# Interleaving the first two column blocks of a later layer in a two-layer mixer kernel

## The diff under test

In layers after the first, the first two blocks (windows 2 and 4) are taken in turns: tiles 0, 1, 2 of the first, tiles 0, 1, 2 of the second, tiles 3, 4 of the first, tiles 3, 4 of the second. All other blocks keep their order. Since the tile before is then not always the one just computed, GpSimd now saves each pooling tile's last 16 columns in a small buffer, `utail`, and copies them from there in front of the next. The first two blocks' weights are loaded at the start; the load for block `bi + 2` is issued when the last tile of block `bi` has been added. There are still two weight slots. The generators stay tied to the same tiles, (block, tile) by (block, tile); `load_wout` stays at the second block's first tile.

```diff
+        utail = sb("utail", [128, 4, 16], F32)
...
+        r_utail = [Res(f"utail{g}") for g in range(4)]
...
-            if prev is None:
+            if i == 0:
                 P.add("pool", lambda e: e.memset(G[g_u][:, 0:16], 0.0), writes=[r_Gh[g_u]])
             else:
-                P.add("pool", lambda e: e.tensor_copy(out=G[g_u][:, 0:16], in_=G[prev][:, W:GW]),
-                      reads=[r_G[prev]], writes=[r_Gh[g_u]])
+                P.add("pool", lambda e: e.tensor_copy(out=G[g_u][:, 0:16], in_=utail[:, g, :]),
+                      reads=[r_utail[g]], writes=[r_Gh[g_u]])
+            if i < NT - 1:
+                P.add("pool", lambda e: e.tensor_copy(out=utail[:, g, :], in_=G[g_u][:, W:GW]),
+                      reads=[r_G[g_u]], writes=[r_utail[g]])
...
-        slots = {0: load_win(layers[0], SC_ORDER[0])}
+        order = []
+        for bi, (li, pos) in enumerate(blocks):
+            if li > 0 and pos == 0:
+                order += [(bi, 0), (bi, 1), (bi, 2), (bi + 1, 0), (bi + 1, 1), (bi + 1, 2),
+                          (bi, 3), (bi, 4), (bi + 1, 3), (bi + 1, 4)]
+            elif li > 0 and pos == 1:
+                continue
+            else:
+                order += [(bi, i) for i in range(NT)]
+
+        def load_blk(bi):
+            bli, bpos = blocks[bi]
+            return load_win(layers[bli], SC_ORDER[bpos])
+
+        slots = {0: load_blk(0)}
+        if len(blocks) > 1:
+            slots[1] = load_blk(1)
         deferred = []
         carry = []
-        for bi, (li, pos) in enumerate(blocks):
+        prevs = {}
+        done = {}
+        for (bi, i) in order:
+            li, pos = blocks[bi]
             l = layers[li]
             sc = SC_ORDER[pos]
-            if bi + 1 < len(blocks):
-                nli, npos = blocks[bi + 1]
-                slots[bi + 1] = load_win(layers[nli], SC_ORDER[npos])
-            if pos == 1:
+            if pos == 1 and i == 0:
                 load_wout(l)
             slot = slots[bi]
-            prev = None
-            for i in range(NT):
-                if li == 0 and pos == 0:
-                    if i == 0:
-                        for t in (0, 1, 2):
-                            prenorm_tile(l, t)
-                    if i == 2:
-                        for t in range(3, NT):
-                            prenorm_tile(l, t)
-                pn_gens = [prenorm_gen(layers[pli], t) for (pli, t) in pn_at.get((li, pos, i), [])]
-                run = deferred[:]
-                deferred.clear()
-                gens = []
-                ret = [None]
-                if sc < 4:
-                    gens.append(step_A(l, sc, i, slot, prev, ret))
-                else:
-                    def do_B(sc=sc, i=i, slot=slot, prev=prev, ret=ret, l=l):
-                        ret[0] = step_B(l, sc - 4, i, slot, prev, deferred)
-                    gens.append(one_shot(do_B))
-                if pos == 7 and i >= 1:
-                    gens.append(phase_B_tile(l, i - 1, li == nL - 1))
-                if pos == 0 and li > 0 and i == 0:
-                    gens.append(phase_B_tile(layers[li - 1], NT - 1, False))
-                carry = interleave(carry + gens + pn_gens, cycles=4)
-                prev = ret[0]
-                for fn in run:
-                    fn()
+            prev = prevs.get(bi)
+            if li == 0 and pos == 0:
+                if i == 0:
+                    for t in (0, 1, 2):
+                        prenorm_tile(l, t)
+                if i == 2:
+                    for t in range(3, NT):
+                        prenorm_tile(l, t)
+            pn_gens = [prenorm_gen(layers[pli], t) for (pli, t) in pn_at.get((li, pos, i), [])]
+            run = deferred[:]
+            deferred.clear()
+            gens = []
+            ret = [None]
+            if sc < 4:
+                gens.append(step_A(l, sc, i, slot, prev, ret))
+            else:
+                def do_B(sc=sc, i=i, slot=slot, prev=prev, ret=ret, l=l):
+                    ret[0] = step_B(l, sc - 4, i, slot, prev, deferred)
+                gens.append(one_shot(do_B))
+            if pos == 7 and i >= 1:
+                gens.append(phase_B_tile(l, i - 1, li == nL - 1))
+            if pos == 0 and li > 0 and i == 0:
+                gens.append(phase_B_tile(layers[li - 1], NT - 1, False))
+            carry = interleave(carry + gens + pn_gens, cycles=4)
+            prevs[bi] = ret[0]
+            for fn in run:
+                fn()
+            done[bi] = done.get(bi, 0) + 1
+            if done[bi] == NT and bi + 2 < len(blocks):
+                slots[bi + 2] = load_blk(bi + 2)
         for fn in deferred:
             fn()
         deferred.clear()
```

## The computation

```python
for l in range(DEPTH):                       # DEPTH = 2, D_MODEL = 1024
    hn = rmsnorm(x, pre_norm[l])
    proj = jnp.einsum('bsd,dc->bsc', hn, w_in[l])
    b_a, c_a, h_a, z_a = (proj[..., i*A:(i+1)*A] for i in range(4))      # A = 512
    u_b, z_b = proj[..., 4*A:4*A+P], proj[..., 4*A+P:]                   # P = 512
    y_a = b_a * causal_depthwise_conv3(c_a * h_a, conv_w[l], conv_b[l])
    y_a = y_a * jax.nn.silu(z_a)
    # trailing mean over windows 2, 4, 8, 16 (one per channel group), minus u, then a 128x128 map
    y_b = multiscale_pool(u_b, w_pool[l], pool_scale[l]) * jax.nn.silu(z_b)
    out = jnp.einsum('bsc,cd->bsd', jnp.concatenate([y_a, y_b], -1), w_out[l])
    x = x + rmsnorm(out, post_norm[l])
```

## Baseline

| | |
|---|---|
| time, median of two | 606.69 us (605.72 to 607.66) |
| profiled execution | 606.07 us, span of its slowest core 604.5 us |
| TensorE busy | 516.4 us, 85% of the span |
| VectorE, ScalarE, GpSimd busy | 57%, 45%, 14% |
| matmuls begun in 285 to 300, 300 to 315 us | 78, 65 |
| in 315 to 330, 330 to 345, 345 to 360 us | 25, 41, 54 |
| granted clock, 315 to 330, 330 to 345, 345 to 360 us | 0.77, 0.66, 0.89 |
| VectorE busy in these three (of 15 us) | 12.67, 10.57, 9.34 |

### Its profile

One profiled execution on the slowest core, in us unless ns is written; L12 is line 12 of the kernel. 1 busy time (PEld: TensorE's weight loads), 2 busy tenths in 40 slices (PEclk: granted clock), 3 DMA queues, 4 the chain that ended last, 5 costly groups with the idle time before them and its releaser, 6 DMA issues.

```text
span 604.5 us, 9280 instructions; the slowest of 8 cores (600.2 to 604.5 us)
## 1 busy us (share of the span) xinstructions
PE 516.4 (85%) x2760; PEld 270.3 (45%) x2760; DVE 343.3 (57%) x592; ACT 269.2 (45%) x505; POOL 85.2 (14%) x149
## 2 busy tenths in 40 slices
PE   0466999799999989999984689989999989999980
PEld 0122555355555545455431245445555545544540
DVE  0354878854444405457769768885344341654666
ACT  0647333232332335787875723223323225566651
POOL 2000221112232200000100012111322220000003
PEclk9996999999999989999996789999999999999996
DMA  8970194240404110000200039413040300211323
GB/s 197 236 223 2 22 159 60 40 71 1 71 1 70 12 25 1 0 2 2 35 2 0 1 44 166 68 23 51 1 70 9 62 2 2 98 64 66 115 112 114
DMA packets 30929, 34.74 MB, mean 57 GB/s; under 512 B 2080, under 2 KB 28832, under 8 KB 30880
## 3 DMA queue, kind: packets, MB, share of 16 engines
q0 software_dynamic: 19776, 17.04, 19.7%
q1 hardware_dynamic: 11104, 17.11, 8.7%
HBM read 42.67 MB, written 8.52 MB: 85 GB/s over the span
## 4 chain that ended last, share of the span: by engine, by line
PE 64%; DVE 15%; issue 6%; ACT 6%; DMA 5%; POOL 2%; DVEq 0%; SPq 0%; ACTq 0%; POOLq 0%
PE bank L323 45%; PE bank L442 14%; DMA x_sb<-xT 5%; DVE g L400 4%; DVE xs_sb L277 4%; DVE bt L468 2%; PE bank L452 2%; DVE x_sb L473 2%; POOL y_sb L369 1%; PE bank L264 1%; ACT g L353 1%; PE bank L301 1%; PE bank L422 1%; DVE g L366 1%; ACT sq L450 1%
## 5 line engine op out<-in xcount | busy, mean ns | idle before, releaser
L323 PE MATMUL bank<-xs_sb,win 128*128 128x416 bf16 x1920 | 357.0, 344 | 10.7 <-DVE xs_sb L277 9.7
L323 PEld LDWEIGHTS bank<-xs_sb,win 128*128 128x128 bf16 x1920 | 189.1, 99 | 165.3 <-issue 21.8
L442 PE MATMUL bank<-y_sb,wout 128*128 128x416 bf16 x640 | 125.6, 342 | 9.8 <-POOL g L347 7.9
L442 PEld LDWEIGHTS bank<-y_sb,wout 128*128 128x128 bf16 x640 | 62.5, 99 | 62.0 <-issue 15.0
L369 POOL TENSOR_TENSOR y_sb<-g 128x416 bf16<-128x416 f32 x40 | 42.6, 1064 | 290.7 <-DVE g L366 287.8
L356 DVE SCALAR_TENSOR_TENSOR g<-g,par_sb 128x416 f32<-128x416 f32 x40 | 26.1, 652 | 99.5 <-ACT g L353 95.6
L277 DVE SCALAR_TENSOR_TENSOR xs_sb<-x_sb,par_sb,g 128x416 bf16<-128x416 f32 x80 | 46.3, 647 | 40.4 <-ACT g L254 40.4
L400 DVE TENSOR_TENSOR g<-g 128x416 f32<-128x416 f32 (+4 forms) x100 | 59.5, 595 | 16.0 <-ACT g L384 6.3
L468 DVE SCALAR_TENSOR_TENSOR bt<-ob,par_sb,bl 128x416 f32<-128x416 f32 x80 | 51.4, 646 | 26.9 <-ACT bl L464 26.9
L448 ACT ACTIVATE ob<-bank 128x416 f32<-128x416 f32 x80 | 41.4, 517 | 55.8 <-PE bank L442 42.6
L351 ACT ACTIVATE g<-bank 128x416 f32<-128x416 f32 x40 | 20.7, 517 | 77.5 <-PE bank L323 72.6
(11 more groups left out here) (34 smaller groups left out, 248.3 us busy)
## 6 DMA issues: line engine op xcount, KB each, us to landing
x_sb<-xT SPq DMA_DIRECT2D x5, 1664.0 KB, 25.6
oT<-x_sb SPq DMA_DIRECT2D x40, 208.0 KB, 2.0
win<-w_in POOLq DMA_DIRECT2D x8, 1024.0 KB, 9.4
win<-w_in POOLq DMA_DIRECT2D x8, 512.0 KB, 8.1
wout<-w_out POOLq DMA_DIRECT2D x2, 2048.0 KB, 20.2
wpool<-w_pool POOLq DMA_DIRECT2D x2, 128.0 KB, 15.7
par_sb<-par SPq DMA_DIRECT2D x1, 68.5 KB, 2.1
```

Of the source, the lines that this page charges most:

```text
L323: ins = e.matmul(banks[b][:, 0:W], lhsT=win_sb[slot][:, k, q * 128:(q + 1) * 128], rhs=xs_sb[:, k, tcols(i)], start=(k == 0), stop=(k == K ...
L442: ins = e.matmul(banks[b][:, 0:W], lhsT=wout_sb[:, k, m * 128:(m + 1) * 128], rhs=y_sb[:, k, tcols(i)], start=(k == 0), stop=(k == KC - 1))
```

## Timing with the edit

Run time stayed within half a per cent, down by 0.47%.

With the change the kernel takes 603.68 us (median of 12; before, measured beside it, 606.81 us): ratio 0.9953, 95% interval 0.9937 to 0.9969. By the ratio that is 2.9 us less (1.9 to 3.8); the two medians are 3.1 us apart. The profiled execution took 604.53 us.

The account below looks back on a forecast made before the run. Bound by TensorE (85% busy), except at the layer hand-over, where it waits for VectorE. Gain 5.6 us less 2.9 us of waiting for weights leaves 2.7: 606.7 - 2.7 = 604.0 us, range 600.5 to 607.3.

Parts of the forecast that it names:

- The filled hole: Second layer's first block, tile 4: its 3.9 us wait for scaled input and 1.7 us of low clock go, 5.6 us.
- Work that needs nothing new: Hand-over to second layer: TensorE has three second-block tiles, 9 us, ready; VectorE's last scaled tile comes about a microsecond later.
- The late weights: Ahead of the third block, TensorE waits 8.1 + 0.8 - 6.0 = 2.9 us for its weights, shrinking 5.6 to 2.7.
- two ahead: Weight loads: with two slots, each is issued where it was before, when the slot's last reader is done.
- The strongest way to the other side: Third block's load takes 12 us or more, the wait drops the clock again, time 609 us; no separate chance given.
- The output weights out of the way: Second layer's output weights, issued near 334 and taking 20.2 us, land before the third block's load begins.
- the copies free: New tail copies add 32 x 0.4 = 12.8 us to GpSimd, ahead of nobody that is late.

## Looking back

### Why the prediction was right

**The main cause.** The kernel got faster because TensorE has ready work while VectorE finishes the last scaled tile of the new layer. Before, TensorE stood 3.8 to 4.1 us ahead of tile 4 of the second layer's first block, on every core, and then ran that tile's 16 matmuls in 4.5 to 4.7 us instead of 2.98, at a lower granted clock: 5.4 to 5.7 us together. With the change both are gone on all eight cores. When the order alone was put back, with the new copies and the new load loop kept, the wait was 3.95 us and the tile 4.66 us again on the slowest core, and the kernel took 605.96 us, 0.9991 of before (0.9978 to 1.0003), against 603.68 us and 0.9953 (0.9937 to 0.9969) with the change.

**The filled hole, forecast at 5.6 us: right.** The Trainium skill, "TensorE: Matmul & The Clock Gate", the part on the clock gate, says that the engine has two clock levels, 1.2 and 2.4 GHz, and that idling leads to the lower one. The trace agrees: after 3.94 us of idling the tile took 4.66 us, and with the engine kept busy the granted clock from 345 to 360 us is 1.00 where it was 0.89.

**"Work that needs nothing new": the step that failed.** The prediction let three tiles of the second block pass TensorE without a stop, and had VectorE only a microsecond later with its last scaled tile. That lateness was right: the scaled tile was done 20.0 us after the first matmul of the first block's tile 2, where before it was 19.2. But the pooling work of the moved tiles goes through VectorE too, for the first of them between the two halves of that scaled tile (L279), for the second right behind it (L405 and L412 are pooling steps). Timeline of VectorE after, 338 to 356 us, slowest core, then its busy time, granted clock, DMA share and GB/s from 342.4 to 351.6 us:

```profile
342.38 2.34 DVE L279 SCALAR_TENSOR_TENSOR xs_sb<-x_sb,par_sb,g 128x416 bf16<-128x416 f32 x4 [1.62 <-ACT g L256]
344.64 1.28 DVE L405 TENSOR_TENSOR g<-g 128x418 f32<-128x418 f32 x2
...
346.92 2.33 DVE L279 SCALAR_TENSOR_TENSOR xs_sb<-x_sb,par_sb,g 128x416 bf16<-128x416 f32 x4
...
349.73 1.28 DVE L405 TENSOR_TENSOR g<-g 128x418 f32<-128x418 f32 x2
351.12 0.59 DVE L412 SCALAR_TENSOR_TENSOR pb<-g 128x416 bf16<-128x416 f32 x1
```

```profile
342.40:351.60 9.20, 8.66 (x17) 1.00 0.93 146
```

It is busy 8.66 of 9.20 us, and TensorE waits 1.56 us for the pooling result of the second block's tile 1, on all eight cores; ahead of it stand one or two tenths for tile 0, and 1.5 us on one core. This price of about 1.8 us was not in the sum. The time from the first matmul of the first block's tile 2 to the first matmul of the third block bears it out: with the third block's weights loaded early and no core waiting for them it is 35.1 us in the median of the cores, 3.7 less than the 38.8 before, so that 1.9 of the 5.6 us are missing without any late weights.

**The late weights, a wait of TensorE ahead of the third block, forecast at 2.9 us: the mechanism right, the size too large.** With two slots, "two ahead" issues no load earlier than before, and only two tiles, 6.0 us, stand behind the first block's last tile. The wait came on the cores where the load was slow: from 0 to 2.2 us, about 1.0 us on average, and on one core another 1.7 us of low clock behind it. The forecast took the page's median of eight loads, 8.1 us, and 0.8 us from the tile to the issue. This load was issued 0.6 us after the tile and landed in 5.4 to 7.5 us, by core: 0.6 + 5.4 - 6.0 = 0.0 and 0.6 + 7.5 - 6.0 = 2.1. With the same weights loaded some 25 us earlier, into the unused half of a slot, no core waited, and the same stretch, from tile 2 to the third block, was 34.8 to 35.2 us on seven cores where it had been 35.1 to 37.4.

**The sum.** Forecast: 5.6 - 2.9 = 2.7 us. Measured, by that stretch in the median of the cores: 38.8 - 36.1 = 2.7 us, and by the ratio 2.9 us (1.9 to 3.8). The parts were rather 5.6 - 1.8 - 1.0 = 2.8: a missing term and a term that was too large cancelled. The time of 604.0 us was right on the whole and partly by luck.

**The strongest way to the other side, a load of 12 us or more and 609 us: it did not come.** With the change no core's load took more than 7.5 us, and the low clock followed on one core of eight. (By the prediction's own terms, 606.7 + 12 + 0.8 - 6.0 + 1.7 - 5.6, that way ends at 609.6 us.) Such a load was seen only where it stood behind the output weights, as told next.

**The output weights out of the way, the copies free: right.** The output weights were issued at 334.24 us, and when the third block's load began at 358.56, nothing was left of them: from 352 to 358 us the DMA share was 0.00 (slowest core). That this mattered was seen with one tile between instead of three: the output weights were then only 7 us ahead of that load on the slowest core, it took 13.7 us to land there and 10.3 to 13.9 us on the eight cores, and six cores waited up to 2.6 us; the kernel took 605.0 us. With the output weights issued just behind it the load landed in 7.2 us on the slowest core and 5.5 to 8.2 us on the eight, no core waited, and the kernel took 0.9949 of before (0.9933 to 0.9965), where it had taken 0.9974 (0.9959 to 0.9989). The Trainium skill, "DMA: Bandwidth & Descriptors", section "SWDGE vs HWDGE vs iDMA", says that only one queue is allocated for the loads that GpSimd issues; these two runs agree, 13.7 us behind 2 MB and 7.2 us ahead of it. The new copies, 12.6 us of GpSimd in all, cost nothing that shows when the old order is put back and the copies are kept.

**Open.** Whether removing the weights' wait shortens the whole kernel beyond the change is not settled by the slowest core: 0.9939 (0.9918 to 0.9959) beside 0.9953 (0.9937 to 0.9969). The mean span over all cores and executions is 602.3 us before, 599.0 with the change and 598.3 with those weights early as well; that speaks for some 0.7 us (single executions scatter by 0.4 to 0.5), but the two were not measured side by side. Why the same load lands in 5.4 us on one core and in 7.5 us on another was not tried.

### What to carry to other kernels

Where an engine waits for the end of a chain at a seam between two layers, move ready work into the hole, and price that work on the engine that ends the chain as well as on the one that waits: 9 us of ready matmuls filled a hole of 4 us, but 1.8 us came back because the same tiles load VectorE. One tile was enough to fill most of it: 0.95 to 1.19 us of waiting were left, and 2.0 us on the cores where the tile ahead ran wholly at full clock. Interleaving two blocks also shortens the time that their successor's load has: count what is left behind the slot's last reader against issue plus landing, and look at what stands in the same queue ahead of it.

### What the runs showed of the hardware

The same 512 KB load of weights landed in 5.4 us on core 0 and in 7.5 us on core 5 of one execution, and on neither was another load of weights under way when it was issued (355.14 and 358.56 us). Stretches of the kernel after in which that load runs and the next one is not yet issued (last columns: granted clock, DMA share, GB/s), core 0 and then core 5:

```profile
356.00:360.00 4.00, 4.00 (x24) 2.25 (x23) 2.35 (x5) 1.55 (x3) 0.73 (x4) 1.00 1.02 132
```

```profile
360.00:364.00 4.00, 4.00 (x24) 2.10 (x22) 2.93 (x5) 1.34 (x3) 0.51 (x2) 1.00 0.95 84
```

The DMA engines are about as busy on both and move 132 and 84 GB/s. Cores 4 and 5, both at 7.5 us, issued within 0.4 us of each other by their own traces, and cores 0 and 1, at 5.4 and 5.5 us, 4 us apart; but the cores' traces start each at its own zero, so that this is a hint and not shown.

The second surprise is how little idling can be followed by the low clock, and that its length alone does not tell: with one tile between, 2.02 us of waiting ahead of tile 4 were followed by 4.5 us for its 16 matmuls and 0.95 to 1.19 us by 2.97. But ahead of the third block, 2.11 us were followed by 2.97 us on one core of the kernel after and 2.19 us by 4.66 on another, and with one tile between 2.00 us by 4.66.
